# Layer 1 attention: PSUM banks shared out anew, the turning of a pair moved one pair later, the quotients moved ahead of the copy

### What does this kernel compute?

```python
def sink_attention(qb, k, v, sink, mask):
    s = jnp.einsum('bqhgd,bkhd->bhgqk', qb, k).astype(jnp.float32) * (HEAD_DIM ** -0.5)
    if mask is not None:
        s = jnp.where(mask, s, NEG_INF)
    sk = jnp.broadcast_to(sink.astype(jnp.float32)[None, :, :, None, None], s.shape[:-1] + (1,))
    p = jax.nn.softmax(jnp.concatenate([s, sk], axis=-1), axis=-1)[..., :-1]
    return jnp.einsum('bhgqk,bkhd->bqhgd', p.astype(v.dtype), v)
...
h = rms_norm(x, norm_g[0]) * (1 + sc1) + sh1
mixed, kv = mixer_window_gqa(h, mix, ctx_kv)
x = x + g1 * rms_norm(mixed, norm_g[1])
```

### What does the change do?

Scores take banks 0 and 1 in turn; the pair's output takes banks 2 and 3 in turn; the turned pair stays in bank 4. PE turns a pair one pair later than before (two pairs behind the output being written), and DVE copies it in two pairs later, after the quotients of the newest pair instead of ahead of them. `ob` has three buffers instead of two. The same is done for the context groups and the latent group; there a head has three score tiles.

```diff
-    ob_t = sb("ob", [128, 2, 256], BF16)
+    ob_t = sb("ob", [128, 3, 256], BF16)
...
-    OB = Rotation([ob_t[:, i, :] for i in range(2)])
+    OB = Rotation([ob_t[:, i, :] for i in range(3)])
...
-            bs = bank(("S", 1, g, i), (0, 1, 2))
+            bs = bank(("S", 1, g, i), (0, 1))
...
-            bo = bank(ok, (3,)) if hp == 0 else PS[ok]
+            bo = bank(ok, (2, 3)) if hp == 0 else PS[ok]
...
-                if i % 2 == 1 and i >= 3:
-                    turned(("O", 1, g, i // 2 - 1), (4,))
+                if i % 2 == 1 and i >= 5:
+                    turned(("O", 1, g, i // 2 - 2), (4,))
                 out1(g, i)
-            turned(("O", 1, g, 15), (4,))
+            for n in (14, 15):
+                turned(("O", 1, g, n), (4,))
...
-                bs = bank(("S", 1, 2, i, k2), (0, 1, 2))
+                bs = bank(("S", 1, 2, i, k2), (0, 1))
...
-            bo = bank(ok, (3,)) if hp == 0 else PS[ok]
+            bo = bank(ok, (2, 3)) if hp == 0 else PS[ok]
...
-                if i % 2 == 1 and i >= 3:
-                    turned(("O", 1, 2, i // 2 - 1), (4,))
+                if i % 2 == 1 and i >= 5:
+                    turned(("O", 1, 2, i // 2 - 2), (4,))
                 out_s1(i)
-            turned(("O", 1, 2, 7), (4,))
+            for n in (6, 7):
+                turned(("O", 1, 2, n), (4,))
...
                 if i % 2 == 1:
-                    if n:
-                        pair_in(g, n - 1)
                     heads_out(("O", 1, g, n), n % 8)
-            pair_in(g, 15)
+                    if n >= 2:
+                        pair_in(g, n - 2)
+            for n in (14, 15):
+                pair_in(g, n)
...
                 if i % 2 == 1:
-                    if n:
-                        pair_in(2, n - 1)
                     heads_out(("O", 1, 2, n), n)
-            pair_in(2, 7)
+                    if n >= 2:
+                        pair_in(2, n - 2)
+            for n in (6, 7):
+                pair_in(2, n)
```

### What does the profiler show before the change?

How to read it: one execution, slowest core, us unless ns; L and a number is a source line. 1 busy time by engine, 2 the same in 40 slices (tenths; PEclk the granted TensorE clock), 3 DMA queues, 4 the chain that set the end, 5 groups by cost and what they waited for, 6 DMA issues and landing times.

```text
span 1473.7 us, 20681 instructions; the slowest of 8 cores (1461.6 to 1473.7 us)
## 1 busy us (share of the span) xinstructions
PE 1246.1 (85%) x7322; PEld 611.0 (41%) x7322; DVE 528.6 (36%) x1075; ACT 589.1 (40%) x1152; POOL 69.3 (5%) x132
## 2 busy tenths in 40 slices
PE   1489988888786899999999997778788799999892
PEld 0233444343343344444454443344345365555442
DVE  1222465543744242100122365534545421022236
ACT  2334575446776441122111356634586512211131
POOL 1000001000000000000011000000000010000100
PEclk7699998999988899999999999969687999999996
DMA  8937657160000314232976432104003053431403
GB/s 151 222 65 187 129 93 128 33 112 1 1 1 1 58 16 76 43 60 48 163 134 120 74 63 53 34 23 87 1 1 58 0 92 60 72 62 25 79 23 120
DMA packets 31379, 101.95 MB, mean 69 GB/s; under 512 B 6960, under 2 KB 10160, under 8 KB 25520
## 3 DMA queue, kind: packets, MB, share of 16 engines
q0 software_dynamic: 20480, 78.79, 31.5%
q1 hardware_dynamic: 10800, 21.85, 4.4%
HBM read 167.87 MB, written 11.53 MB: 122 GB/s over the span
## 4 chain that ended last, share of the span: by engine, by line
PE 75%; DVE 8%; ACT 6%; issue 5%; DMA 5%; DVEq 0%; ACTq 0%; SPq 0%; POOL 0%; POOLq 0%
PE ps L369 36%; PE ps L460 14%; PE ps L436 6%; PE ps L531 4%; PE ps L375 3%; DMA s_ring<-modw 2%; PE ps L364 2%; PE ps L628 2%; DVE s_tdve L1306 2%; DVE s_x L1308 2%; PE ps L616 1%; PE ps L647 1%; PE ps L744 1%; PE ps L384 1%; ACT s_sqr L885 1%
## 5 line engine op out<-in xcount | busy, mean ns | idle before, releaser
L369 PE MATMUL ps<-s_h,s_ring 128*128 128x512 bf16 (+1 forms) x2736 | 576.0, 371 | 21.3 <-ACT s_h L903 9.5
L369 PEld LDWEIGHTS ps<-s_h,s_ring 128*128 128x128 bf16 x2736 | 269.8, 100 | 309.5 <-issue 46.6
L1463 DVE TENSOR_TENSOR s_r<-s_tact,ps 128x512 bf16<-128x512 f32 (+1 forms) x132 | 85.0, 644 | 465.1 <-PE ps L369 442.5
L460 PE MATMUL ps<-s_r,s_ring 128*128 128x512 bf16 (+1 forms) x1056 | 222.1, 368 | 9.0 <-DMA s_ring<-w_down 9.0
L1019 ACT ACTIVATE s_tact<-ps 128x512 f32<-128x512 f32 (+1 forms) x132 | 74.0, 561 | 314.6 <-PE ps L369 313.2
L460 PEld LDWEIGHTS ps<-s_r,s_ring 128*128 128x128 bf16 x1056 | 105.1, 100 | 118.5 <-issue 14.3
L907 ACT ACTIVATE s_m<-ps 128x512 f32<-128x512 f32 (+2 forms) x128 | 70.7, 553 | 159.9 <-PE ps L460 80.2
L364 PE MATMUL ps<-s_sqr,s_ones 128*128 128x512 bf16 (+1 forms) x200 | 72.7, 390 | 50.9 <-ACT s_sqr L885 49.5
L436 PE MATMUL ps<-s_h,s_ring 128*128 128x512 bf16 (+1 forms) x384 | 89.5, 380 | 8.2 <-ACT s_h L968 6.0
L885 ACT ACTIVATE s_sqr<-s_m 128x512 bf16<-128x512 f32 (+1 forms) x104 | 60.6, 596 | 82.0 <-DVE s_m L1471 81.9
L903 ACT ACTIVATE s_h<-s_tdve,s_mpar 128x512 bf16<-128x512 f32 (+1 forms) x96 | 65.4, 707 | 52.5 <-DVE s_tdve L1298 52.5
(11 more groups left out here) (119 smaller groups left out, 965.5 us busy)
## 6 DMA issues: line engine op xcount, KB each, us to landing
s_ring<-modw POOLq DMA_DIRECT2D x24, 1024.0 KB, 10.3
s_ring<-w_gu POOLq DMA_DIRECT2D x44, 512.0 KB, 6.2
s_ring<-w_down POOLq DMA_DIRECT2D x32, 352.0 KB, 5.9
s_ring<-w_in POOLq DMA_DIRECT2D x10, 1024.0 KB, 9.7
s_x<-xp SPq DMA_DIRECT2D x2, 2048.0 KB, 11.9
s_ring<-w_out POOLq DMA_DIRECT2D x4, 1024.0 KB, 9.1
yT<-s_x SPq DMA_DIRECT2D x16, 256.0 KB, 2.0
s_x<-xe SPq DMA_DIRECT2D x1, 2048.0 KB, 40.7
```

What stands on the lines that cost most here:

```text
L369: m = e.matmul(out, wv[:, k, c0:c0 + 128], h[:, k, s0:s0 + W], start=k == 0, stop=k == 7)
L460: m = e.matmul(bk[:, 0:W], wv[:, j, :], hid(j, g, W), start=j == 0, stop=j == JH - 1)
L1463: e.tensor_tensor(hid(j, g, W), TA[ks][:, 0:W], PS[ku][:, 0:W], ALU.mult).then_inc(*DVE_DONE.mark(("hid", l, g, j), ("free", ku), ("free", ...
```

### How long did it take before?

| | us |
|---|---|
| three runs | 1477.41, 1500.53, 1596.1 |
| median | 1500.53 |
| the profiled execution's own time | 1475.24 |
| its span on the slowest core (the others from 1461.6) | 1473.7 |
| PE busy | 1246.1 (85%) |
| ACT busy | 589.1 (40%) |
| DVE busy | 528.6 (36%) |
| granted PE clock, the slowest core | 0.911 of full speed |
| layer 1 attention, about | from 905 to 1117 in the span |

### What did the forecast say?

PE was taken as bound by the one output bank in layer 1's context attention. Gains of 15 us less 6 us in group 2 gave 9 us, 1475 to 1466 us, range 1450 to 1482 us.

### Did it help?

About level: a run takes 0.34% more time than it did.

| | kernel before | changed kernel |
|---|---|---|
| median of 22 runs | 1478.67 us | 1483.15 us |
| lowest | 1474.28 us | 1479.91 us |
| profiled execution's own time | 1475.24 us | 1482.61 us |
| its span on the slowest core | 1473.7 us | 1481.0 us |

The change made the kernel slower by a third of a per cent: ratio 1.0034, 95% interval 1.0025 to 1.0043, about 5 us. In some executions the cores of one die run at a lower granted clock and take longer (1655.64 and 1670.61 us are such times), and the ratios and the times given one by one leave those out.

The account below looks back on a forecast made before the run.

Parts of the forecast that it names:

- 15 us gained in the context groups: Layer 1's context attention: a second output bank removes PE's waits for DVE; stretch gains of 2, 4, 7 and 2 us.
- 6 us lost in group 2: Group 2: three score tiles on two banks, about 0.4 us for each of 16 heads.
- 13 us to the time up to 981 us in the span: Context attention: 2 us in the first stretch, 4 us from 935 to 958, 7 us from 958 to 981.
- 2 us to the rest: Context attention after 981 us, where swaps and the output projection's single bank pace PE: 2 us gained.
- The 4 us for the time from 935 to 958 us: Context attention: PE busy 10.65 of 15.06 us with DVE and ACT half free, so 4 us gained.
- the 29 us of waits: Context attention: output matmuls waiting for quotients 21.8 us, the turning 7.0 us; nearly all would leave PE.
- the third tile must wait for the exponential of the first: Group 2: a head's third score tile finds both banks taken; about 0.4 us a head, 6 us for 16 heads.
- The 0.4 us: Group 2, wait per head: exponential starts after 0.6 us, takes 0.45 us, against some 0.8 us of PE score work.
- The 0.8 us: Group 2: PE's score work before the third tile, taken as some 0.8 us covering part of the exponential's wait.
- ACT's 22.46 busy us of 24: Group 2: the forecast noted that ACT is busy 22.46 of 24 us in the stretch where the third tile waits.
- The rival that was named: All three groups: two score banks tie PE to queued ACT, 0.4 us for 80 heads, 32 us; no separate chance given.
- a pair's time: Context attention: the next pair has its own bank, so DVE's quotients get a pair's time; no separate size.

### Why was the prediction right or wrong?

The forecast was 1466 us, 9 us faster, from 15 us gained in the context groups less 6 us lost in group 2. The kernel became 5 us slower (ratio 1.0034, interval 1.0025 to 1.0043), just outside the range that ended at 1482 us.

**The main cause.** The scores of group 2 went from three PSUM banks to two, while each of its heads has three score tiles. The kernel before with that one line changed took 1498.65 and 1499.06 us, against 1475.74 us at the lowest beside it, and group 2's attention went from 50.1 to 72.2 us. The changed kernel with group 2's banks put back took 1466.19 us instead of 1483.15.

**The gain in the context groups: its cause was right, its size in part by luck.** The forecast gave 15 us for taking the output matmuls' wait for quotients away, and the stage went from 147.3 to 131.8 us, 15.5 us. With only the context groups' banks changed and the old order kept the kernel took 1461.48 us (ratio 0.9888), so the second output bank is what pays. The distribution was off, so the sum came out by shares that did not: the forecast gave 13 us to the time up to 981 us in the span, nearly all of group 0's part, and 2 us to the rest, and 17.1 us came in group 0 and none in group 1. Of the 17.1 us, 7.3 came from faster matmuls (clock 0.78 to 0.92). The 4 us for the time from 935 to 958 us were read from a window that covers 943 to 958 only. And not all of the 29 us of waits that the forecast meant to win back were the context groups': of the turning's 7.0 us, 5.7 lay behind 1060 us, in group 2. Of the 21.8 us of waits for quotients 17.9 lay in group 0 and 3.9 in group 1, which is why group 1 had little to win. That only a part would come back was forecast, and new waits show where the rest went: in the context groups of the changed kernel the turning waited 7.4 us for the copy out of bank 4, and the sums of the norms 6.9 us for ACT's squares.

**The loss in group 2: the step that failed.** The forecast saw that the third tile must wait for the exponential of the first, and priced it at 0.4 us for each of 16 heads, 6 us. The mechanism was right and the size was off: the stage grew by 21.8 us. The 0.4 us was the bare round from PE to ACT and back, taken from a stretch in which ACT took up the exponential at once. By its own terms it is 0.25 us (0.6 us to the exponential's start and 0.45 us for it, less 0.8 us of score matmuls in between). The 0.8 us was too long: it came from a row in which six matmuls took 1.24 us, at a granted clock of 0.50, and in the changed kernel four of them took 0.50 us. So even with ACT idle the wait was 0.57 us. Two more things were left out.

- The queue. ACT's program has the norms and the projection's copy and square between the exponentials. In the changed kernel 16 waits took 15.9 us, 0.99 us each; it was 0.57 us where ACT was idle before the exponential and 1.85 us where a copy, a square and two steps of a norm's root ran just before it. With the rest of group 0's norm done ahead of the stage, 15 of the 16 waits took 0.68 us on average and none over 1.2 us. The forecast named ACT's 22.46 busy us of 24 itself and did not let it into the price.
- The clock. The stage has as many matmuls as before, and yet PE was busy 56.1 us in it instead of 46.2. The granted clock fell from 0.76 to 0.68, that is, PE spent more of the stage at its 1.2 GHz level and less at 2.4 GHz, with a wait in every head. For core 1 of before and core 0 of after, the slowest of each, 22.8 us more are 12.9 us of idling and 9.9 us of slower matmuls. The clock alone varies too: with the change in the context groups only, group 2's waits were much the same on every core and its clock lay between 0.72 and 0.81, the stage between 50.0 and 53.3 us. The fall is clear of that: PE was busy 42.8 to 46.2 us on the cores before and 52.4 to 56.1 after.

PE's lines for group 2's projection and scores show the same, first before, then after (busy us, mean ns of one | idle before):

```profile
L436 PE MATMUL ps<-s_h,s_ring 128*128 128x512 bf16 x64 | 18.4, 440 | 0.2
L787 PE MATMUL ps<-s_m 64*128 64x256 bf16 (+1 forms) x96 | 16.1, 307 | 0.6 <-ACT s_r L925 0.5
```

```profile
L436 PE MATMUL ps<-s_h,s_ring 128*128 128x512 bf16 x64 | 25.1, 565 | 0.0
L788 PE MATMUL ps<-s_m 64*128 64x256 bf16 (+1 forms) x96 | 18.9, 320 | 15.9 <-ACT s_r L927 15.9
```

The projection's 64 matmuls wait for nothing in either kernel and took 6.7 us longer. With group 2's banks alone put back they took 18.6 us again, at a clock of 0.76. Four stretches of 4 us in the middle of the changed kernel's group 2 show the clock (the third number from the end) between its levels again and again:

```profile
1068.00:1072.00 4.00, 2.15 (x19) 1.09 (x18) 0.08 (x1) 2.79 (x6) 0.00 (x0) 0.85 0.00 0
1072.00:1076.00 4.00, 4.00 (x15) 1.52 (x16) 1.96 (x4) 1.11 (x3) 0.00 (x0) 0.57 0.00 0
1076.00:1080.00 4.00, 2.87 (x26) 1.45 (x24) 2.81 (x7) 2.77 (x6) 0.00 (x0) 1.00 0.00 0
1080.00:1084.00 4.00, 2.00 (x19) 0.94 (x18) 0.93 (x3) 3.32 (x7) 0.00 (x0) 0.85 0.00 0
```

The Trainium skill, page "TensorE: Matmul & The Clock Gate", section "A second HAM failure mode: psum-queue depth-cycling", describes a kernel in which PE idles briefly and often between groups of matmuls as it goes round its banks, and the clock goes to and fro with it; the stretches above agree. Short waits alone need not do it. With the rest of group 0's norm done ahead of group 2, PE idled as long in the stage (18.0 us, one wait of 7.5 and fifteen of 0.68), but the clock was 1.00 through 28 us in the middle of it (0.74 over the stage, which began at 0.50 with the wait of 7.5 us in it), and the projection's matmuls took 18.5 us, as before the change. The stage took 63.6 us. So the idling without most of the clock's loss made 13.5 of the 21.8 us, and the remaining 8.3 went with the norm's work (some 2 us of it sums that moved out of the stage); that the longer waits behind that work pulled the clock down fits the rows, but no run shows it by itself.

**The rival that was named** had the two score banks tie PE to ACT in all three groups, for 1492 us. The side was right and the place wrong. In the context groups, with one tile a head, two banks cost next to nothing: scores waited for an exponential once, for 0.8 us. There a bank comes round every second step, and but for that one time its exponential was done by then.

**The order.** The forecast counted on the quotients getting "a pair's time" from the later turning and gave it no price of its own. (The copy came one pair later too, and behind the newest pair's quotients.) It brought nothing and seems to cost a little: the kernel with the change in the context groups only took 1465.77 us with the new order and 1461.48 us with the old one (the intervals of their ratios, 0.9902 to 0.9942 and 0.9858 to 0.9918, overlap). The turning's waits in the context groups were 9.7 us for quotients with the old order and 11.6 us for the copy with the new one, as both turned pairs share one bank. At the end of a stage two pairs are left to turn instead of one, and the seam took 5.1 us with the new order and 4.1 with the old one, on every core. In group 2 the order made no difference: with three score banks there, the stage took 52.5 us with the new order and 52.6 with the old one.

What stays open: the stages' medians add up to 8.3 us more, and the two profiled executions differ by 7.4, where the timed runs differ by 5; what in the changed kernel's group 2 brings the clock down, the length of the waits or something else that goes with the norm's work; and how much of the 4.3 us between the two orders is real beyond the parts seen on every core.

### What carries over to other kernels?

Count for each stage how many PSUM tiles a step writes before it does other work, and compare that with the banks it rotates through: with two banks for three tiles PE waited for the reader in every step here, in both places that the third tile was put. Price such a wait by the reader's queue at that point, not by its bare latency, and look for what PE's clock does with the gaps: here 0.4 us a head on paper was 1.4 us in the trace (21.8 us over 16 heads), and about 0.84 us with the norm's work out of the way (13.5 us). When one change is applied to stages of different shape, try it in each alone; here the banks for the context groups alone gave 1461.48 us, where the whole change gave 1483.15. The Trainium skill, page "Perfetto Trace Analysis", section "Optimizing Tensor Performance", advises to rotate independent groups of matmuls through different banks so that emptying one overlaps the next; the context groups agree (15.5 us for a second output bank), and group 2 shows that the bank must not come from a rotation that needs it.

### What did the runs show of the hardware?

The granted clock went with the idling in two stages: in group 0's attention 9.8 us less idling came with 7.3 us less busy time for the same matmuls (clock 0.78 to 0.92), in group 2's 12.9 us more idling with 9.9 us more busy time (0.76 to 0.68). No wait in the scores of group 2 was longer than 2.3 us in the changed kernel. The sum of the idling does not fix the clock: with the rest of group 0's norm done ahead of the stage, group 2 had as much idling (18.0 us), the projection's 64 matmuls took 18.5 us as before the change instead of 25.1, and 28 us of it ran at 1.00 with 6.4 us of idling in waits of at most 1.2 us.
